# Top-4-of-32 expert stage: sixteen groups of two experts, two of them split 96 and 32, in place of fifteen pairs and two single experts

## What was changed

The two fullest experts get 96 slots, and each shares its group with one of the two experts that have the fewest tokens, which gets 32. All 16 groups then have two experts and 24 chunks. In the two uneven groups (5 and 10) the 128 slots are three column tiles, 0 to 64 and 64 to 96 for the full expert, 96 to 128 for the slim one, so its weights stream past two tiles of different width. VectorE's ordering of the experts moves four of them in place of two; the first four positions stay as they are, and the transfers of groups 0 and 1 no longer wait for the order. The diff, cut:

```diff
-WIDE, PAIR = "wide", "pair"
-GROUPS = 17
-PASS_GROUPS = NE // 2
-FREE = 2
-WIDE_GROUPS = [6, 11]
-
-
-def shift_of(n):
-
-    return sum(n > w for w in WIDE_GROUPS)
+EVEN = [(0, CAP), (1, CAP)]
+FULL_CAP, SLIM_CAP = 96, 32
+UNEVEN = [(0, FULL_CAP), (1, SLIM_CAP)]
+TILES = {id(EVEN): [(0, 0, 64), (1, 64, 128)], id(UNEVEN): [(0, 0, 64), (0, 64, 96), (1, 96, 128)]}
+GROUPS = NE // 2
+FREE = 4
+UNEVEN_GROUPS = [5, 10]
+FULL_AT = [2 * w for w in UNEVEN_GROUPS]
+SLIM_AT = [2 * w + 1 for w in UNEVEN_GROUPS]
+
+
+def kind_of(n):
+
+    return UNEVEN if n in UNEVEN_GROUPS else EVEN
 
 
 def runs(*also):
 
-    cuts = sorted({0, 1, GROUPS - 1, GROUPS} | {w + i for w in WIDE_GROUPS for i in (0, 1)} | set(also))
-    return [(lo, hi, WIDE if lo in WIDE_GROUPS else PAIR, shift_of(lo)) for lo, hi in zip(cuts, cuts[1:])]
-
-
-WIDE_AT = [2 * w - shift_of(w) for w in WIDE_GROUPS]
+    cuts = sorted({0, 1, GROUPS - 1, GROUPS} | {w + i for w in UNEVEN_GROUPS for i in (0, 1)} | set(also))
...
+            def load_group(pos, at, sems, sm, skip_wait, first_chunk=0, known=False):
+
+                experts = [pos, pos + 1] if known else [expert_at(pos), expert_at(pos + 1)]
+                for i in range(first_chunk, 2 * CHUNKS):
                     if i >= RING or not skip_wait:
                         wait_chunk_used(sp, sm, at, i - RING)
-                    load_chunk(experts[i % len(experts)], i // len(experts), slot_of(i), sems)
+                    load_chunk(experts[i % 2], i // 2, slot_of(i), sems)
...
+            load_group(0, 0, loaded, first, True, RING, known=True)
+            load_group(2, PAIR_ROUNDS, loaded, first, False, known=True)
             sp.wait_ge(s["order_ready"], 1)
-            for lo, hi, kind, shift in runs()[1:]:
-                with sp.Fori(lo, hi) as n:
-                    pos = 2 * n - shift
-                    experts = [expert_at(pos), expert_at(pos + 1)] if kind == PAIR else [expert_at(pos)]
-                    load_group(kind, experts, round_of(n, shift), loaded, first, False)
+            with sp.Fori(2, GROUPS) as n:
+                load_group(2 * n, n * PAIR_ROUNDS, loaded, first, False)
...
+                tiles = TILES[id(kind)]
+                last_tiles = [max(i for i, tile in enumerate(tiles) if tile[0] == x) for x in range(2)]
...
-                    for x in range(experts):
-                        wait_loaded(sems, prefilled, at, chunk_of(kind, c, x))
+                    for x in range(2):
+                        wait_loaded(sems, prefilled, at, 2 * c + x)
                     for t in range(4):
-                        for half in range(2):
-                            rows = half_rows(half)
-                            w = ring[:, slot_of(chunk_of(kind, c, half)), t * 512:(t + 1) * 512]
-                            last = mm(bank[t][rows, :], x_slots[:, c, rows], w, start=False, stop=c == KD - 1)
-                            if t == 3 and (experts == 2 or half == 1):
+                        for i, (x, lo, hi) in enumerate(tiles):
+                            w = ring[:, slot_of(2 * c + x), t * 512:(t + 1) * 512]
+                            last = mm(bank[t][lo:hi, :], x_slots[:, c, lo:hi], w, start=False, stop=c == KD - 1)
+                            if t == 3 and i in last_tiles:
...
+            def sides(kind, pos):
+                at = 0
+                for x, cap in kind:
+                    yield pos + x, slice(at, at + cap), cap
+                    at += cap
+
+            def make_selector(sm, eye, kind, pos):
+                for at, side, cap in sides(kind, pos):
+                    x = v.tensor_copy(selector[:, side], eye[:, bass.ds(at, 1)].broadcast_to([2 * NE, cap]))
                 x.then_inc(sm["selector"], 1)
...
+            placed = FULL_AT + SLIM_AT
+            for i, pos in enumerate(placed):
+                sign = 1.0 if pos in FULL_AT else -1.0
+                tell(v.scalar_tensor_tensor(key[:], count_row, sign * NE, expert_row, ALU.mult, ALU.subtract))
+                for other in placed[:i]:
                     tell(v.memset(key[:, other:other + 1], -FAR))
```

More of the change, by code:

```diff
@@ L47 @@
 NO_RANKS = PASSES * CAP
+MOST = T + CAP // 2
 TB = 88
@@ L62 @@
 SCATTER_BANKS = [4, 5, 6, 7, 2, 3, 6, 7]
-WIDE, PAIR = "wide", "pair"
-GROUPS = 17
-PASS_GROUPS = NE // 2
-FREE = 2
-WIDE_GROUPS = [6, 11]
-def shift_of(n):
-    return sum(n > w for w in WIDE_GROUPS)
+EVEN = [(0, CAP), (1, CAP)]
[9 more added lines that the diff above has]
+    return UNEVEN if n in UNEVEN_GROUPS else EVEN
 def runs(*also):
-    cuts = sorted({0, 1, GROUPS - 1, GROUPS} | {w + i for w in WIDE_GROUPS for i in (0, 1)} | set(also))
-    return [(lo, hi, WIDE if lo in WIDE_GROUPS else PAIR, shift_of(lo)) for lo, hi in zip(cuts, cuts[1:])]
-WIDE_AT = [2 * w - shift_of(w) for w in WIDE_GROUPS]
+    cuts = sorted({0, 1, GROUPS - 1, GROUPS} | {w + i for w in UNEVEN_GROUPS for i in (0, 1)} | set(also))
+    return [(lo, hi, kind_of(lo)) for lo, hi in zip(cuts, cuts[1:])]
 QKV_ORDER = [(kind, 2 * g + j) for g in range(4) for kind in range(3) for j in range(2)]
@@ L476, in slot_of @@
             return RING_A + c if c < RING - RING_A else (len(stream) + c - (RING - RING_A)) % RING_A
[L478 to L486, removed]
         def wait_chunk_used(sp, sm, at, c):
@@ L514, in expert_at @@
                 return sp.value_load(order[0:1, bass.ds(pos, 1)], min_val=0, max_val=NE - 1)
-            def load_group(kind, experts, at, sems, sm, skip_wait, first_chunk=0):
-                for i in range(first_chunk, CHUNKS * len(experts)):
+            def load_group(pos, at, sems, sm, skip_wait, first_chunk=0, known=False):
+                experts = [pos, pos + 1] if known else [expert_at(pos), expert_at(pos + 1)]
+                for i in range(first_chunk, 2 * CHUNKS):
                     if i >= RING or not skip_wait:
                         wait_chunk_used(sp, sm, at, i - RING)
-                    load_chunk(experts[i % len(experts)], i // len(experts), slot_of(i), sems)
+                    load_chunk(experts[i % 2], i // 2, slot_of(i), sems)
             for n, (kind, i) in enumerate(stream):
@@ L548, in _ @@
                 load_chunk(c % 2, c // 2, slot_of(c), loaded)
-            load_group(PAIR, [0, 1], 0, loaded, first, True, RING)
+            load_group(0, 0, loaded, first, True, RING, known=True)
+            load_group(2, PAIR_ROUNDS, loaded, first, False, known=True)
             sp.wait_ge(s["order_ready"], 1)
-            for lo, hi, kind, shift in runs()[1:]:
-                with sp.Fori(lo, hi) as n:
-                    pos = 2 * n - shift
-                    experts = [expert_at(pos), expert_at(pos + 1)] if kind == PAIR else [expert_at(pos)]
-                    load_group(kind, experts, round_of(n, shift), loaded, first, False)
+            with sp.Fori(2, GROUPS) as n:
+                load_group(2 * n, n * PAIR_ROUNDS, loaded, first, False)
@@ L556, in _ @@
             sp.wait_ge(s["flag_ready"], 1)
-            most = sp.value_load(flag[0:1, 0:1], min_val=0, max_val=T)
+            most = sp.value_load(flag[0:1, 0:1], min_val=0, max_val=MOST)
             with sp.If(most > CAP):
                 for c in range(RING):
[L560 to L563, removed]
+                    wait_chunk_used(sp, first, GROUPS * PAIR_ROUNDS - 1, c)
+                load_group(0, 0, more_loaded, more, True)
+                with sp.Fori(1, GROUPS) as n:
+                    load_group(2 * n, n * PAIR_ROUNDS, more_loaded, more, False)
@@ L564, in _ @@
                 with sp.Fori(2, PASSES) as j:
-                    with sp.Fori(0, PASS_GROUPS) as n:
-                        load_group(PAIR, [expert_at(2 * n), expert_at(2 * n + 1)],
-                                   ((j - 1) * PASS_GROUPS + n) * PAIR_ROUNDS, more_loaded, more, False)
+                    with sp.Fori(0, GROUPS) as n:
+                        load_group(2 * n, ((j - 1) * GROUPS + n) * PAIR_ROUNDS, more_loaded, more, False)
                 for c in range(RING):
-                    wait_chunk_used(sp, more, (PASSES - 1) * PASS_GROUPS * PAIR_ROUNDS - 1, c)
+                    wait_chunk_used(sp, more, (PASSES - 1) * GROUPS * PAIR_ROUNDS - 1, c)
@@ L571, in _ @@
             for c in range(5):
-                wait_chunk_used(sp, first, round_of(GROUPS - 1, shift_of(GROUPS - 1)) + PAIR_ROUNDS - 1, c)
+                wait_chunk_used(sp, first, GROUPS * PAIR_ROUNDS - 1, c)
                 if c < 4:
@@ L938, in gather @@
                     last.then_inc(sm["gather_filled"], 1)
-            def half_rows(half):
-                return slice(half * CAP, (half + 1) * CAP)
             def wait_loaded(sems, prefilled, at, i):
@@ L953, in down_bias, with group @@
                    start=True, stop=True).then_inc(s["bd_filled"], 1)
-            def group(sm, sems, prefilled, n, at, kind, first, last_one, end=False):
-                experts = 2 if kind == PAIR else 1
```

(138 more changed lines are left out.)

## The computation

```python
def _moe(x2d, w_router, b_router, w_gate_up, b_gate_up, w_down, b_down):
    logits = x2d.astype(jnp.float32) @ w_router.astype(jnp.float32) + b_router.astype(jnp.float32)
    top_v, top_i = lax.top_k(logits, TOP_K)
    top_w = jax.nn.softmax(top_v, axis=-1)
    gates = jnp.sum(jax.nn.one_hot(top_i, N_EXPERTS, dtype=jnp.float32) * top_w[..., None], axis=1)
    out = jnp.zeros(x2d.shape, jnp.float32)
    for e in range(N_EXPERTS):
        gu = x2d @ w_gate_up[e] + b_gate_up[e]
        gate = jnp.minimum(gu[:, :D_FF], SWIGLU_LIMIT)
        up = jnp.clip(gu[:, D_FF:], -SWIGLU_LIMIT, SWIGLU_LIMIT)
        hid = (up + 1.0) * (gate * jax.nn.sigmoid(SWIGLU_ALPHA * gate))
        ye = hid @ w_down[e] + b_down[e]
        out = out + gates[:, e:e + 1] * ye.astype(jnp.float32)
    return out.astype(x2d.dtype)
```

## Where the time went without the edit

| | |
|---|---|
| time, median of 3 runs | 1590.38 us (1587.06 to 1595.25) |
| the profiled execution's own time | 1594.07 us |
| span of its profile | 1592.3 us |
| TensorE matmul busy | 1464.4 us (92%) |
| VectorE, ScalarE busy | 507.8 us (32%), 253.0 us (16%) |
| granted TensorE clock, mean | 0.972 of full speed |
| chain that ended last | TensorE 72%, DMA 14%, VectorE 8% |
| bytes moved | 462.62 MB, 402.7 MB of them expert weights (384 chunks of 1024 KB) |

### One profiled run, no edit

How to read it: one execution, slowest core, us unless ns; L and a number is a source line. 1 busy time by engine, 2 the same in 40 slices (tenths; PEclk the granted TensorE clock), 3 DMA queues, 4 the chain that set the end, 5 groups by cost and what they waited for, 6 DMA issues and landing times.

```text
span 1592.3 us, 19625 instructions
## 1 busy us (share of the span) xinstructions
PE 1464.4 (92%) x7307; PEld 847.7 (53%) x7307; DVE 507.8 (32%) x1080; ACT 253.0 (16%) x503; POOL 49.6 (3%) x71
## 2 busy tenths in 40 slices
PE   3899999898999999988988999998899999889877
PEld 3587777786788743343343444444344434434356
DVE  1366678777612521121121122112112201201222
ACT  2351323313231200000000010000001000000022
POOL 2010011101000000000000000000000000000000
PEclk9898989999999999999999999999999999999989
DMA  6132323232249399999999989999998999999910
GB/s 185 50 109 67 109 68 123 67 106 83 66 149 371 102 421 420 422 422 422 422 422 422 422 318 418 422 422 422 422 422 318 416 422 422 422 421 421 403 52 28
DMA packets 120447, 462.62 MB, mean 291 GB/s; under 512 B 9783, under 2 KB 68680, under 8 KB 71128
## 3 DMA queue, kind: packets, MB, share of 16 engines
q1 hardware_dynamic: 100304, 447.97, 70.3%
q10 hardware_dynamic: 20080, 13.82, 3.0%
HBM read 455.75 MB, written 6.68 MB: 290 GB/s over the span
## 4 chain that ended last, share of the span: by engine, by line
PE 72%; DMA 14%; DVE 8%; ACT 2%; issue 2%; ACTq 1%; SPq 0%; POOL 0%; DVEq 0%; POOLq 0%
PE bank L973 19%; PE bank L1009 15%; DMA ring<-in_w_gate_up 14%; PE bank L809 9%; PE bank L936 6%; PE bank L1030 4%; PE bank L853 3%; PE bank L681 2%; PE bank L1082 2%; PE bank L887 2%; DVE lent L1627 1%; PE bank L965 1%; PE bank L619 1%; ACTq L1113 1%; PE bank L687 1%
## 5 line engine op out<-in xcount | busy, mean ns | idle before, releaser
L973 PE MATMUL bank<-ring,lent 128*64 128x512 f32 x2176 | 481.3, 595 | 45.6 <-DMA ring<-in_w_gate_up 45.5
L973 PEld LDWEIGHTS bank<-ring,lent 128*64 128x64 f32 x2176 | 157.8, 137 | 356.7 <-issue 339.8
L1009 PE MATMUL bank<-ring,lent 128*64 128x512 f32 x1088 | 241.0, 595 | 0.2 <-ACT lent L1381 0.2
L809 PE MATMUL bank<-lent,ring 128*128 128x264 f32 x896 | 237.2, 410 | 3.3 <-DVE big L1648 1.6
L809 PEld LDWEIGHTS bank<-lent,ring 128*128 128x128 f32 x896 | 171.7, 202 | 38.6 <-issue 8.1
L1800 DVE TENSOR_SCALAR big<-bank 128x512 f32<-128x512 f32 x34 | 21.9, 686 | 429.0 <-PE bank L973 429.0
L1009 PEld LDWEIGHTS bank<-ring,lent 128*64 128x64 f32 x1088 | 75.1, 137 | 143.5 <-issue 135.9
L1375 ACT ACTIVATE big<-big 128x512 f32<-128x512 f32 x34 | 20.9, 631 | 544.0 <-DVE big L1800 544.0
L936 PEld LDWEIGHTS bank<-st,big 88*128 88x128 f32 x816 | 92.4, 192 | 13.5 <-issue 13.0
L936 PE MATMUL bank<-st,big 88*128 88x128 f32 x816 | 95.6, 277 | 0.1
L1818 DVE TENSOR_TENSOR xT<-xT,bank 128x264 f32<-128x264 f32 x136 | 58.4, 429 | 102.3 <-PE bank L1030 100.7
(11 more groups left out here) (328 smaller groups left out, 1135.6 us busy)
## 6 DMA issues: line engine op xcount, KB each, us to landing
ring<-in_w_gate_up SPq DMA_DIRECT2D x256, 1024.0 KB, 17.5
ring<-in_w_down SPq DMA_DIRECT2D x128, 1024.0 KB, 23.0
ring<-in_w_in SPq DMA_DIRECT2D x28, 1024.0 KB, 5.3
st<-in_state_gdn ACTq DMA_DIRECT2D x8, 512.0 KB, 5.0
out<-st ACTq DMA_DIRECT2D x8, 512.0 KB, 3.6
ring<-in_w_gdn_out SPq DMA_DIRECT2D x4, 1024.0 KB, 5.3
ring<-in_w_out SPq DMA_DIRECT2D x4, 1024.0 KB, 9.5
ring<-in_w_ple_gate SPq DMA_DIRECT2D x4, 1024.0 KB, 17.2
```

The lines of the kernel that those rows point to most:

```text
L809: last = mm(b[:, 0:T], w[:, k, o:o + P], aT[:, k, :], start=k == 0, stop=k == KD - 1)
L973: last = mm(bank[t][rows, :], x_slots[:, c, rows], w, start=False, stop=c == KD - 1)
L1009: last = mm(bank[4 + t][rows, :], hT[:, m, rows], w, start=m == 0, stop=m == KD - 1)
```

## Timing with the edit

The kernel now needs 2.9% more time.

The kernel with sixteen groups took 1638.34 us, the median of 4 runs (1634.82 to 1639.29), beside 1590.01 us for the kernel before (4 runs): a ratio of 1.0292, 95% interval 1.0269 to 1.0316. It is 48 us slower, where 1570 us had been forecast.

What follows compares the result with a forecast made beforehand. Weight transfers were taken to bound the expert stage except around the two wide groups; removing their 20.4 us of queue idling gave 1590.4 - 20.4 = 1570 us, range 1564 to 1584, with nothing lost in the uneven groups.

Steps and rivals of the forecast that it cites:

- What bounds the stage: Expert stage: weight transfers set the pace except around the two wide groups; removing those saves 20.4 us of lost transfer time.
- the pauses of the queue there: Transfer queue around the wide groups: 321, 381, 367 and 332 GB/s in place of 422, 20.4 us lost.
- That three tiles run side by side: Uneven groups: three tiles expected to overlap like two 64-column ones; even at one and a half times, 21 us more.
- That the ring of chunks gives 30 us of slack: Weight ring in uneven groups: 12 chunks hold 30 us, so lagging the transfers by 15 us loses nothing.
- the lag of 15 us that the forecast allowed: Uneven group at 74 us lags the transfers by 15 us; each later group wins back 6.4 us.
- The strongest other way: Uneven groups: unequal tiles don't overlap, 42 us or more each, ring fills for 15 to 25 us, 1606 us; slower: 0.11.
- The sorting of four experts on VectorE: Added sorting takes some 7 us, falling where TensorE has 27.6 us of matmuls ahead.

## Review

### Why the prediction was wrong

**The main cause.** In the two uneven groups each step (one block of 512 weight columns) has matmuls on one 64-column tile and two 32-column tiles, and TensorE doesn't run these two widths side by side. The wide one takes a turn of its own and the two narrow ones another, each as long as a full step of 0.863 us, with 0.13 us for every change of width. A step takes 1.985 us, a group 106.9 us in place of 53.3, and the queue of weight transfers, with the ring full, stands still for 69 us in all where the kernel before lost 20. Everything else alike, four tiles of 32 columns took 1568.44 us and three of 64, 32 and 32 took 1638.34.

**What bounds the stage: right.** The forecast held that the transfers set the pace except around the two single-expert groups, and that the pauses of the queue there, 20.4 us, were what one group fewer could save. With two plain 64-column tiles in the uneven groups (slots 64 to 96 then computed with the wrong expert's weights) the kernel took 1570.28 us beside 1591.99 for the kernel before (the median of 7 runs made with it), and the queue ran at 421 GB/s or more in every window in which the kernel before or the one after had paused. The saving measured is 21.7 us (interval 16 to 29), with 20.4 forecast.

**That three tiles run side by side: wrong.** This is the step that failed. The forecast allowed the matmuls of an uneven group half their time more at worst, 21 us; the group grew by 53.6 us. The trace of the kernel before showed overlap only for two tiles of 64 columns, and the forecast carried it over to 64 + 32 + 32 without a row for it. It also read the overlap from matmul records of 593 ns each; such a record lasts 605 ns where the widths take turns, so its length shows nothing. The time of a step does: 0.863 us for two 64-column tiles, 1.985 for the three. With the middle tile left out of most steps, so that they had one 64-column and one 32-column matmul, gate-up still took 63.33 us, against 63.52 with all three: so it is neither the third matmul nor the second reading of the same weights. With four 32-column tiles the same group took 59.65 us, paced by the transfers. The Trainium skill, "TensorEngine Tiling (Array Packing)", section "Tiling Modes", lists 128×64 and 128×32 as separate configurations and says under "Key Properties" that changing the mode, not just the tile, drains the engine. By that rule every uneven step drains it twice. The runs agree: matmuls of two widths take turns, and a change costs 0.12 to 0.13 us beyond the turn that it ends. The Trainium skill, "TensorE: Matmul & The Clock Gate", Part 3 (packing small matmuls), holds that matmuls on different 32-column tiles run concurrently. The trace agrees: eight steps with four of them take 7.08 us, and eight with two 64-column ones 7.07.

**That the ring of chunks gives 30 us of slack: mis-sized.** The forecast held that a group 15 us behind the transfers would cost nothing, since all 12 chunks of the ring, 30 us, must fill before the queue pauses. The runs show 13 us. On the lag of 15 us that the forecast allowed, this error alone would have cost some 2 us a group, an estimate that would have left the time within the forecast range; it counts because the lag was 47.2 us. TensorE fell behind the transfers by 106.9 - 59.7 = 47.2 us in an uneven group, and the queue, at 305, 201 and 274 GB/s in three windows of 30 us in place of 422, paused for 34.6 us of it, so 12.6 were absorbed. With the wide tile's matmuls put first the group took 98.3 us, 38.6 behind, and the queue, at 374, 205 and 324 GB/s in three windows, paused for 25.8: 12.8 absorbed. The rows of the kernel before held nearly the same figure: a single-expert group took 53.3 us while its 12 chunks took 29.8 us of transfer (half of 59.7), 23.5 behind, and the pause was 10.1: 13.4 absorbed. That the rest of the ring goes to the uneven pace within a group (no chunk is given back between gate-up and the first steps of down, while they keep arriving) is argued and wasn't tried apart. The chain of the kernel before gives its size in a pair group, as an estimate. The wait for the last gate-up transfer ends at 867.39 us, and the first steps of down end at 883.95:

```profile
880.37 3.58 PE bank L1009 x16
```

In these 16.6 us, at 2.49 us a chunk (59.7 / 24), 6.7 of the 12 chunks arrive in a group that is not behind at all, and some 13 us are left.

**The strongest other way: right in kind, too small.** The forecast named tiles of unequal width that don't overlap, at 42 us or more for a group and 1606 us in all. The kind is what happened, but each pause was 34.6 us, where 1606 us stands for 18. Of these 16.6 us, 11.6 come from the group, which grew by 53.6 us and not 42, since each change of width costs 0.13 us. The other 5.0 come from the ring: with a lag of 35.6 us a pause of 18 means 17.6 absorbed, which is not the 30 of the forecast's own sum either, and 12.6 were. With the pauses as measured the sum is 1590.0 - 20.4 + 2 x 34.6 = 1638.8 us, against 1638.34; this is an account made afterwards, and single runs lie further apart than the two do.

**The sorting of four experts on VectorE: right.** It was held to take some 7 us while TensorE has other work. From the start of gate-up in group 0 to that in group 1 TensorE took 49.9 us in the kernel before and in the one after, and from 560 to 860 us the transfers ran at 420 GB/s or more in both, so neither waited for it. The total time alone couldn't tell 7 us from none: the interval of the kernel with plain tiles is wider.

### What to carry to other kernels

Overlap of column tiles was seen here only for tiles of one width. When slots are split unevenly, try all tiles at the narrowest width in use, as four tiles of 32 columns did here at no cost in time, rather than mix widths in a step. Read overlap from the time of a step, and not from the length of a record. If widths must be mixed, put the matmuls of one width together, which took 8.6 us off each 107 us group. And size a ring's slack by how much lag an existing slow stretch absorbed in the trace (13 us here), and not by its capacity (30 us).

### What the runs showed of the hardware

- One 64-column and one 32-column matmul of fp32, on column tiles that don't touch, take turns: a gate-up with 28 such steps of 32 takes 63.33 us, where 32 steps of two 64-column ones take 27.62 us.
- Four 32-column matmuls with 512 columns of fp32 each run side by side: eight steps take 7.08 us, where two 64-column ones take 7.07, although a step of four has eight weight loads (of 109 ns each in the mean, 256 of them in 8.7 us of busy time).
- A 64-column matmul of fp32 that runs alone takes about as long as two side by side: its two weight loads come 0.43 us apart, 0.86 us for the matmul, beside 0.863 us for a step of two.
- A change of width costs 0.12 to 0.13 us.
